# Sample rows projected token-major in four column tiles, transposed back, with joined pool steps

### Which function is being tuned?

```python
def _project(x, norm_w, w_in, q_norm_w, k_norm_w):
    z = _rms(x, norm_w) @ w_in              # 1024 -> 2304
    # z -> q 512 | k 128 | v 128 | gate_attn 512 | u 512 | gate_pool 512; q and k RMS-normed per head
...
def reference(...):
    # prompt: 16384 tokens; sample: 128 rows, one token each, with caches of 128 keys/values and 15 rows of u
    o_attn = softmax over window 128 with sinks (8 heads x 64, 2 kv heads)
    o_pool = ((trailing mean of u over 2/4/8/16) - u) @ w_pool[g] * pool_scale
    y = x + concat(o_attn * silu(g_a), o_pool * silu(g_p)) @ w_out
    # also returned: last keys, values and rows of u (prompt), caches shifted by the new row (sample)
```

### Which lines change?

The 16 sample rows, padded with zeros to 32, become the stationary operand. One step (`zt`) multiplies them with 16 feature blocks in four column tiles of the array, 512 columns each, and fills one bank token-major; a second (`zk`) does V and K in two column tiles. VectorE copies the first bank and ScalarE the second to SBUF (into the norm weights' tile, no longer read by then), and TensorE transposes them back (`tt`, `tk`). The square, copy and norm steps read the banks in their new layout. The new row of u and the new values are stored from the token-major copies, so `snu` leaves TensorE and VectorE. The four `spl` steps and the four `pp.s.g` steps become one each.

```diff
 PE order
-... z.3.6 z1.3.14@2 z.3.14 nrm.3.6@3 z1.s.0@1 z.s.0
-z1.3.2@3 z.3.2 nrm.s.0@0 z1.3.7@2 z.3.7 ga1.2.1@3 ga.2.1 nrm.3.7@0 ga1.2.2@1 ga.2.2 ga1.2.3@0 ga.2.3
-snu@2 pp.s.0@3 pp.s.1@1 pp.s.2@0 snk@2 ssc.0@3 pp.s.3@1 z1.3.8@0 ssc.1@2 z.3.8 out1.1.1.0@1 z1.2.9@3
+... z.3.6 z1.3.14@2 z.3.14 nrm.3.6@3 zt.s@1 zk.s@0 z1.3.2@3
+z.3.2 tk.s@0 z1.3.7@2 tt.s@1 z.3.7 ga1.2.1@3 ga.2.1 nrm.s.0@3 nrm.3.7@3 ga1.2.2@1 ga.2.2 ga1.2.3@0 ga.2.3 pps@3
+snk@2 ssc.0@3 z1.3.8@0 ssc.1@2 z.3.8 out1.1.1.0@1 z1.2.9@3
 ACT order
-... z.3.14 z.s.0 sgs z.3.2 nrm.s.0 z.3.7 nrm.3.7 ga.2.1 ga.2.2 ga.2.3 ssc.0
+... z.3.14 zk.s z.3.2 z.s.0 sgs z.3.7 ga.2.1 nrm.s.0 nrm.3.7 ga.2.2 ga.2.3 ssc.0
 DVE order
-... nq.3.6 spl.0 spl.1 spl.2 pd.3.0 nq.s.0 spl.3 nq.3.7 pd.3.2 snu pp.s.0 pp.s.1 pp.s.2 snk pp.s.3 ssc.0
+... nq.3.6 zt.s pd.3.0 spl nq.s.0 nq.3.7 pd.3.2 pps snk ssc.0
 build_program
-hTs = sb("hT2", [128, 8, NSMP], BF16)
+hTs = sb("hT2", [128, 8, 32], BF16)
+zst, zkv = nwb[:, 0:TT], nwb[0:64, TT:TT + 128]
 tensor engine, z1/z of the sample rows
-for i in range(9 * half, 9 * half + 9):
-    for k in range(8):
-        if i < 17:
-            h.matmul(bank[:, i * N:(i + 1) * N], win[:, SMPJ[i], k, :], H[:, k, :], ...)
-        else:
-            ins = h.matmul(bank[0:N, SMPV:SMPV + 128], H[:, k, :], win[:, V, k, :], ...)
+elif kind == "zt":
+    ...
+    for k in range(8):
+        for i in range(4):          # SMPJ = (Q0, U0, GA0, GP0)
+            ins = h.matmul(bank_of(step)[32 * i:32 * i + 32, :].rearrange("p (c d) -> p c d", c=4),
+                           hTs[:, k, :], win[:, SMPJ[i]:SMPJ[i] + 4, k, :], start=(k == 0),
+                           stop=(k == 7), tile_position=(0, 32 * i))
+elif kind == "zk":
+    ...
+    for k in range(8):
+        for i in range(2):
+            ins = h.matmul(bank_of(step)[32 * i:32 * i + 32, 0:128], hTs[:, k, :],
+                           win[:, (V, K)[i], k, :], ..., tile_position=(0, 32 * i))
+elif kind == "tt":
+    pe.wait_ge(s_dve, C.by_dve[("zt", SMP)])
+    for c in range(4):
+        ins = h.transpose(bank[:, c * 128:(c + 1) * 128], zst[:, c * 128:(c + 1) * 128], identf)
+elif kind == "tk":
+    pe.wait_ge(s_act, C.by_act[("zk", SMP)])
+    h.transpose(bank_of(step)[:, 0:64], zkv, identf[0:64, 0:64])
+elif kind == "pps":
+    pe.wait_ge(s_dTs, 1)
+    for g in range(4):
+        ins = h.matmul(bank_of(step)[:, g * N:(g + 1) * N], wpool[:, g, :], dTs[:, g, 0:N], ...)
 scalar engine
+elif kind == "zk":
+    h.activation(out=vsb[:], in_=bank_of(step)[0:N, 0:128], func=AF.Copy)
+    h.activation(out=zkv, in_=bank_of(step)[0:64, 0:128], func=AF.Copy)
 vector engine
+elif kind == "zt":
+    h.tensor_copy(out=zst, in_=bank_of(step)[:])
 sync engine, the new row of u
-h.dma_start(out=nps_d[:, 14, :], in_=usf)
+h.dma_start(out=nps_d[:, 14, :], in_=zst[32:32 + N, :])
```

More of the change, by code:

```diff
@@ L52 @@
 _CACHE = {}
-SMPJ = [K] + list(range(Q0, Q0 + 4)) + list(range(U0, U0 + 4)) + list(range(GA0, GA0 + 8))
-SMPV = 18 * NSMP
+SMPJ = (Q0, U0, GA0, GP0)
 ENGINES = ("PE", "ACT", "DVE", "POOL", "SP")
@@ L82 @@
         pv.1.5 nrm.3.0@3 sc.1.7 z.3.4 z1.3.17@1 pv.1.6 z.3.17 z1.2.0@3 pv.1.7 z.2.0 z1.3.16@2 z.3.16 nrm.2.0@0
-        z1.3.9@1 z.3.9 z1.3.3@2 z.3.3 z1.3.6@0 nrm.3.9@3 z.3.6 z1.3.14@2 z.3.14 nrm.3.6@3 z1.s.0@1 z.s.0
-        z1.3.2@3 z.3.2 nrm.s.0@0 z1.3.7@2 z.3.7 ga1.2.1@3 ga.2.1 nrm.3.7@0 ga1.2.2@1 ga.2.2 ga1.2.3@0 ga.2.3
-        snu@2 pp.s.0@3 pp.s.1@1 pp.s.2@0 snk@2 ssc.0@3 pp.s.3@1 z1.3.8@0 ssc.1@2 z.3.8 out1.1.1.0@1 z1.2.9@3
+        z1.3.9@1 z.3.9 z1.3.3@2 z.3.3 z1.3.6@0 nrm.3.9@3 z.3.6 z1.3.14@2 z.3.14 nrm.3.6@3 zt.s@1 zk.s@0 z1.3.2@3
+        z.3.2 tk.s@0 z1.3.7@2 tt.s@1 z.3.7 ga1.2.1@3 ga.2.1 nrm.s.0@3 nrm.3.7@3 ga1.2.2@1 ga.2.2 ga1.2.3@0 ga.2.3 pps@3
+        snk@2 ssc.0@3 z1.3.8@0 ssc.1@2 z.3.8 out1.1.1.0@1 z1.2.9@3
         nrm.3.8@2 z.2.9 out.1.1.0 z1.3.5@2 nrm.2.9@0 z.3.5 out1.1.1.1@1 out.1.1.1 spv@02 sc.2.0 fin_u@3
@@ L104 @@
         sc.1.4 z.2.14 ga.2.0 sc.1.5 z.3.1 sc.1.6 z.3.0 nrm.3.0 sc.1.7 z.3.4 z.3.17 z.2.0 z.3.16 nrm.2.0 z.3.9
-        z.3.3 nrm.3.9 z.3.6 nrm.3.6 z.3.14 z.s.0 sgs z.3.2 nrm.s.0 z.3.7 nrm.3.7 ga.2.1 ga.2.2 ga.2.3 ssc.0
+        z.3.3 nrm.3.9 z.3.6 nrm.3.6 z.3.14 zk.s z.3.2 z.s.0 sgs z.3.7 ga.2.1 nrm.s.0
+        nrm.3.7 ga.2.2 ga.2.3 ssc.0
         ssc.1 z.3.8 nrm.3.8 z.2.9 nrm.2.9 z.3.5 sc.2.0 sc.2.1 z.3.15 sc.2.2 sc.2.3 sc.2.4 sc.2.5 ga.3.0 sc.2.6
@@ L116 @@
         xh.16 mk.1.3 xh.17 pd.2.2 out.1.0.0 eb.1.1 pp.2.2 pp.2.0 out.1.0.1 mk.1.4 pd.2.3 mk.1.5 mk.1.6 pp.2.3
-        eb.1.2 nq.3.0 mk.1.7 eb.1.3 nq.2.0 nq.3.9 pd.3.1 nq.3.6 spl.0 spl.1 spl.2 pd.3.0 nq.s.0 spl.3 nq.3.7
-        pd.3.2 snu pp.s.0 pp.s.1 pp.s.2 snk pp.s.3 ssc.0 ssc.1 nq.3.8 out.1.1.0 nq.2.9 out.1.1.1 sepi fin_u
+        eb.1.2 nq.3.0 mk.1.7 eb.1.3 nq.2.0 nq.3.9 pd.3.1 nq.3.6 zt.s pd.3.0 spl nq.s.0 nq.3.7
+        pd.3.2 pps snk ssc.0 ssc.1 nq.3.8 out.1.1.0 nq.2.9 out.1.1.1 sepi fin_u
         mk.2.0 pd.3.3 out.s.0.1 mk.2.1 out.1.2.0 eb.2.0 out.1.2.1 mk.2.2 mk.2.3 out.1.3.0 eb.2.1 mk.2.4 mk.2.5
@@ L167, in __init__ @@
                 labels = [("sden",), ("sx",)]
+            elif kind == "tt":
+                labels = [("z", SMP, K)]
             else:
@@ L186, in __init__ @@
             kind = st[0]
-            if kind in ("z", "ga", "tr", "out", "ssc", "xt", "nrm", "pp", "kt", "hist", "snk", "snu", "fin_u"):
+            if kind in ("z", "ga", "tr", "out", "ssc", "xt", "nrm", "pp", "kt", "hist", "snk", "fin_u",
+                        "zt", "zk", "tt", "tk", "pps"):
                 self.filled[st] = len(self.filled) + 1
@@ L193, in __init__ @@
                 self.oblk.append((st[1], st[2]))
+        self.filled[("z", SMP, K)] = self.filled[("tt", SMP)]
         squared = [st[1:] for st in orders["ACT"] if st[0] == "z" and is_qk(st[2])]
@@ L196, in __init__ @@
         for st in orders["ACT"]:
-            if (st[0] == "z" and not is_qk(st[2])) or st[0] in ("ssc", "nrm", "ga"):
+            if (st[0] == "z" and not is_qk(st[2])) or st[0] in ("ssc", "nrm", "ga", "zk"):
                 self.by_act[st] = len(self.by_act) + 1
@@ L200, in __init__ @@
             kind = st[0]
-            if kind in ("out", "pp", "kt", "hist", "snk", "snu", "fin_u"):
+            if kind in ("out", "pp", "kt", "hist", "snk", "fin_u", "zt", "pps"):
                 self.by_dve[st] = len(self.by_dve) + 1
@@ L211, in __init__ @@
                 self.by_dve[("sx",)] = len(self.by_dve) + 1
+        self.by_dve[("tk", SMP)] = self.by_dve[("z", SMP, K)]
 class Queue:
@@ L317, in build_program @@
         pnb = sb("pnb", [16, 2, 4, NSMP], BF16)
-        vsf = sb("vsf", [16, 128])
+        zst, zkv = nwb[:, 0:TT], nwb[0:64, TT:TT + 128]
         vsb = sb("vsb", [16, 128], BF16)
@@ L389, in bank_of, with by_group @@
             return B[line.of[label]]
+        def by_group(bank):
+            return bank[:].rearrange("p (c i b) -> p c i b", c=4, i=4)
         def half_bank(label):
@@ L489, in _ @@
                                 rows_there(pe, n)
-                        for gi in range(9) if src == SMP else (1, 2) if (src, j) == (HALO, U0) else (j // 2,):
+                        for gi in (1, 2) if (src, j) == (HALO, U0) else (j // 2,):
                             pe.wait_ge(s_win[gi], 16)
                         bank_free(pe, ("z", src, j))
-                    if src == SMP:
-                        for i in range(9 * half, 9 * half + 9):
-                            for k in range(8):
-                                if i < 17:
-                                    h.matmul(bank[:, i * N:(i + 1) * N], win[:, SMPJ[i], k, :], H[:, k, :],
-                                             start=(k == 0), stop=(k == 7))
-                                else:
-                                    ins = h.matmul(bank[0:N, SMPV:SMPV + 128], H[:, k, :], win[:, V, k, :],
-                                                   start=(k == 0), stop=(k == 7))
-                    elif (src, j) == (HALO, U0):
+                    if (src, j) == (HALO, U0):
                         for g in range(2 * half, 2 * half + 2):
@@ L523, in _ @@
                         ins.then_inc(s_fill, 1)
+                elif kind == "zt":
+                    rows_there(pe, XSMP)
+                    pe.wait_ge(s_ones, 3)
+                    for gi in range(9):
+                        pe.wait_ge(s_win[gi], 16)
+                    bank_free(pe, step)
+                    for k in range(8):
[3 more added lines that the diff above has]
+                                           stop=(k == 7), tile_position=(0, 32 * i))
+                    ins.then_inc(s_fill, 1)
+                elif kind == "zk":
+                    rows_there(pe, XSMP)
+                    pe.wait_ge(s_ones, 3)
+                    pe.wait_ge(s_win[0], 16)
+                    bank_free(pe, step)
+                    for k in range(8):
+                        for i in range(2):
+                            ins = h.matmul(bank_of(step)[32 * i:32 * i + 32, 0:128], hTs[:, k, :],
```

(95 more changed lines are left out.)

### What did one profiled run look like?

The page is one execution under the profiler, slowest core; times in us unless marked ns, Lnnn a source line. Parts: engine busy times, 40 slices in busy tenths (PEclk is TensorE's granted clock), DMA queues, the critical chain, the costliest instruction groups (busy, mean ns, idle before and its releaser), DMA issues.

```text
span 268.8 us, 5382 instructions; the slowest of 8 cores (263.1 to 268.8 us)
## 1 busy us (share of the span) xinstructions
PE 248.1 (92%) x1763; PEld 122.0 (45%) x1763; DVE 148.1 (55%) x252; ACT 182.4 (68%) x277; POOL 85.9 (32%) x92
## 2 busy tenths in 40 slices
PE   5979899999899999999998799949999999999995
PEld 1446454555344444434454354534445444444442
DVE  1763443168768895333338992312614986875563
ACT  4646779889999896667798767725663748336900
POOL 2494000156715684300008634301404112212210
PEclk9988999999999999999999999977999999999999
DMA  6999999999996997600264984920002363951033
GB/s 160 300 205 211 199 213 153 166 230 212 300 236 115 195 301 192 135 4 0 88 81 106 130 226 77 141 40 0 2 7 78 92 222 103 260 202 80 1 160 156
DMA packets 24172, 38.84 MB, mean 144 GB/s; under 512 B 14800, under 2 KB 15344, under 8 KB 24001
## 3 DMA queue, kind: packets, MB, share of 16 engines
q1 hardware_dynamic: 19919, 27.50, 39.6%
q0 software_dynamic: 4080, 10.88, 22.3%
q10 hardware_dynamic: 146, 0.11, 0.2%
HBM read 34.67 MB, written 11.21 MB: 171 GB/s over the span
## 4 chain that ended last, share of the span: by engine, by line
PE 62%; DMA 11%; issue 8%; ACT 8%; DVE 6%; POOL 3%; ACTq 1%; SPq 0%; DVEq 0%; POOLq 0%
PE B L520 25%; PE B L624 14%; PE B L534 6%; DMA win<-w_in 4%; DMA hT<-hn 3%; PE BS L568 3%; DMA spf<-sp 3%; DVE hn L819 3%; PE BO L588 2%; PE B L544 2%; PE B L511 2%; ACT hn L718 2%; DVE dT L863 2%; PE B L497 1%; DMA xb<-xh 1%
## 5 line engine op out<-in xcount | busy, mean ns | idle before, releaser
L520 PE MATMUL B<-hT,win 128*128 128x512 bf16 x408 | 98.5, 384 | 0.8 <-DVE kTn L848 0.4
L624 PE MATMUL B<-wout,mixT 128*128 128x512 bf16 x256 | 61.5, 379 | 0.1
L520 PEld LDWEIGHTS B<-hT,win 128*128 128x128 bf16 x408 | 38.3, 99 | 43.8 <-issue 5.2
L1047 POOL TENSOR_TENSOR mixt<-og,sga 128x512 bf16<-128x512 f32 x16 | 22.3, 1393 | 80.6 <-DVE og L905 58.8
L790 ACT ACTIVATE PT<-BS 128x1024 bf16<-128x1024 f32 x32 | 32.7, 1023 | 21.7 <-PE BS L568 14.6
L1029 POOL TENSOR_TENSOR pta<-uT 128x527 f32<-128x527 f32 x16 | 17.9, 1116 | 77.3 <-ACT uT L759 35.4
L624 PEld LDWEIGHTS B<-wout,mixT 128*128 128x128 bf16 x256 | 23.3, 97 | 27.6 <-issue 3.2
L890 DVE TENSOR_TENSOR PT<-PT,cstf 128x1024 bf16<-128x1024 bf16 x32 | 25.4, 798 | 16.7 <-ACT PT L790 16.7
L534 PE MATMUL B<-win,hT 128*128 128x512 bf16 x128 | 30.4, 379 | 0.0
L848 DVE SCALAR_TENSOR_TENSOR qTn<-B,cstf,lnb 128x512 bf16<-128x512 f32 x16 | 12.0, 751 | 27.3 <-ACT lnb L784 27.2
L819 DVE SCALAR_TENSOR_TENSOR hn<-xb,st,nwb_s 128x1024 bf16<-128x1024 f32 x16 | 22.8, 1427 | 5.9 <-ACT st L724 5.5
(11 more groups left out here) (140 smaller groups left out, 298.3 us busy)
## 6 DMA issues: line engine op xcount, KB each, us to landing
xb<-xh SPq DMA_DIRECT2D x12, 512.0 KB, 7.1
yb<-xh SPq DMA_DIRECT2D x12, 512.0 KB, 6.5
y<-yb SPq DMA_DIRECT2D x12, 512.0 KB, 4.2
win<-w_in POOLq DMA_DIRECT2D x9, 512.0 KB, 19.7
xb<-xh POOLq DMA_DIRECT2D x4, 512.0 KB, 16.8
wout<-w_out POOLq DMA_DIRECT2D x8, 256.0 KB, 40.3
y<-xb SPq DMA_DIRECT2D x3, 512.0 KB, 2.6
nks<-ck SPq DMA_DIRECT2D x3, 256.0 KB, 4.3
```

Source lines behind the costliest of these rows:

```text
L520: ins = h.matmul(bank[:, 0:T], win[:, j, k, :], H[:, k, 0:T], start=(k == 0), stop=(k == 7))
L624: ins = h.matmul(bank[:], mixT[src % 2][:, m, b * 128:(b + 1) * 128], wout[:, m, nh * 512:(nh + 1) * 512], start=(m == 0), stop=(m == 7))
L1047: h.tensor_tensor(out=mixt[:], in0=og[:], in1=sga[:, b, :], op=ALU.mult).then_inc(s_mixa, 1)
```

### How fast was the old version?

| what | value |
|---|---|
| measured time, median of 3 runs | 269.84 us (269.04 to 270.36) |
| span of the profiled execution (slowest core, core 1) | 268.8 us |
| spans of cores 0 to 7 | 267.7, 268.8, 265.3, 266.2, 267.7, 263.1, 263.7, 265.3 us |
| PE busy | 248.1 us (92%), 1763 matmuls |
| ACT busy | 182.4 us (68%) |
| DVE busy | 148.1 us (55%) |
| POOL busy | 85.9 us (32%) |
| chain that ended last | PE 62%, DMA 11%, issue 8%, ACT 8%, DVE 6% |

### What was predicted before the run?

TensorE was taken to bound the kernel at the change; on core 1 savings of 5.3 (stretch), 1.6 (clock), 0.4 (state transposes) and 0.7 us (pool) sum to 8.0, elsewhere about 4. Forecast 263.0 us, range 260.5 to 266.5.

### What happened to the run time?

New time over old: 1.0097, so slower.

The changed kernel takes 272.66 us (median of 10 runs), the kernel before 270.18 us in runs of its own beside them. The ratio is 1.0097, with a 95% interval from 1.0064 to 1.0129: slower by about 1%, where 263.0 us were forecast. The ratios here compare fast runs only, so they differ a little from the ratio of the two medians; left out is one of these ten runs, 294.89 us, in which cores 0 to 3 ran at a lower granted clock.

A forecast was written before the change was run, and what follows sets the result against it.

The forecast's parts named there:

- Tiled projection: Sample projection on TensorE: 32 matmuls of 512 columns in four overlapping column tiles take about 1.8 us.
- V and K and the transposes: Sample projection: V and K take about 0.4 us, the five added transposes 0.5 us.
- The four transposes of the state row: State row of the samples on TensorE: these transposes fall away, 0.4 us less.
- I allow 0.6 us for a bank wait: Ahead of V and K: TensorE waits 0.6 us, since the norm chain freeing the bank has less time.
- The clock should stay up, 1.6 less: Matmuls behind the sample projection: TensorE no longer comes out at half clock, 1.6 us less.
- Joined pool steps: Pool steps of the sample rows: joining them saves the two waits between them, about 0.7 us.
- The pause of 3.95 us in the old projection: Core 1, between two runs of 16-column matmuls: no semaphore explains it; it is part of the 8.65 us replaced.
- The way to a slower kernel that the prediction named: Sample projection: pause moves later, column tiles run one after another (6.8 us), copies hold up banks: about 271 us; slower 0.03.
- Most of the gain should arrive: After the stretch to the end: TensorE is busy nearly throughout; a little off for ScalarE's exponentials and earlier transfers.

### Why was the prediction wrong?

The prediction held that TensorE bounds the stretch in which the sample rows are projected, that 144 short matmuls and a pause become about 2.7 us of column-tiled work and transposes with one short wait for a bank, and that TensorE's saving therefore reaches the end, 8 us on the slowest core and 4 us on cores without the pause: 263.0 us. Measured were 272.66 us against 270.18 us, a ratio of 1.0097 (1.0064 to 1.0129).

The main cause is the new order of steps with the banks it names, not the projection. The change placed the norm matmul of the sample rows behind a gate block and directly ahead of the next norm matmul, all three in one bank, while q and k of the sample rows hold two banks and a block of tile 3 holds the fourth. TensorE then waits for ScalarE to read the gate block (0.89 us), for its table load and logarithm (1.90 us), and for VectorE to free the next bank (0.67 us); with 0.72 us ahead of V and K and 0.86 us ahead of the first score step, 5.0 us in all on core 3. Behind the waits the clock falls. From the first matmul of the sample projection to the first score matmul of the sample rows, called the stretch below, core 3 took 19.69 us against 18.05 before. The waits beyond the 0.6 us allowed (4.4 us) and the half clock (1.7 us) make 6.1 us of it; without them it would be about 13.6 us, an estimate.

Putting this order of norm steps into the kernel before, with its old projection, made it 2.6% slower (276.34 against 269.71 us), with the same 0.89 and 1.90 us of waits and one bank free meanwhile. Changing only the order and banks of the changed kernel, so that V and K come one block later and 8 matmuls stand between the two norm matmuls, brought its ratio to the kernel before from 1.0097 to 0.9995 (0.9956 to 1.0033; 268.90 us), level with before.

- Tiled projection, forecast 1.8 us: right, 32 matmuls of 512 columns took 1.91 us, so the four tiles overlap. The Trainium skill, TensorEngine Tiling (Array Packing), section "Key Properties", says that different tiles can load weights and multiply in parallel; the trace agrees. Its section "PSUM Bottleneck" warns that after such a speedup emptying PSUM may become the limit; the trace shows TensorE waiting for banks of PSUM, but the bank was held by a chain of norm steps and not by a slow copy, and the same waits came with the old projection, so they do not come from that speedup.
- V and K and the transposes, forecast 0.4 and 0.5 us: somewhat small, 0.62 for the 16 matmuls, and 0.27 and 0.60 us for the five transposes. The four transposes of the state row fell away, as forecast (on core 3 before, the next matmul began 0.43 us after their start).
- "I allow 0.6 us for a bank wait": this step failed, and it is the main one. The wait meant, ahead of V and K, was 0.72 us, but it was the only one looked for. The new lists of steps stood in the diff, and walking the four banks through them would have shown the other three, 3.5 us, and the one ahead of the score step, 0.86 us.
- "The clock should stay up, 1.6 less": failed in its result. It does stay up through the tiled projection (granted 1.00), but falls to 1.2 GHz for part of the stretch behind the waits: 16 matmuls took 5.30 us on core 3, where they take 3.61 at 2.4 GHz. With the order altered so that 2.7 us of waits were left, spread over three places, the stretch of core 3 ran at 1.00, and on all eight cores it took 15.5 us.
- Joined pool steps, forecast 0.7 us: nothing came of it. The two waits (0.20 and 0.32 us) went, and the first score step now waits 0.86 us for the joined step's bank. With another bank for the score step, on top of the altered order, 0.23 us of that wait was left.
- The pause of 3.95 us in the old projection is gone, as forecast, and so is that of the other cores that had one. This is why the slowest core stood to gain more than the others. In the mean of the cores the stretch was 18.1 us before, though, not the 21.1 us of the core from which the sum was drawn up.
- The way to a slower kernel that the prediction named, about 271 us, had three conditions: the pause moves to a later place, the column tiles run one after another, and the copies before the transposes hold up the next banks. Only the last was near, with another holder of the bank (norm steps in place of copies); the other two did not come about, so the nearness of 271 to the 272.66 us measured is in part luck.
- "Most of the gain should arrive": only in part. In the kernel with the altered order the stretch was 2.6 us shorter than before (15.5 against 18.1 us), and the measured time was merely equal. Five of its eight cores wait 0.5 to 2.2 us in a later stage for a transposing transfer, and all of them 0.3 us for GpSimd's product, which none did before; on three of its cores the clock falls once near 203 us, in a stage where before it fell on one core. What makes the transfers late is open.

The profiled execution of the change has its slowest core, 5, about 4 us late before the stretch is reached: ScalarE there waits 1.98 us for an input block at 27 us, and 8 matmuls at 33.5 us take 3.62 us, twice their full-clock time. The lists of steps are the same there in both kernels, and other executions have other slowest cores; that the change has no part in this delay is likely, not tested.

### What carries over to other kernels?

When a change makes one engine's work shorter, what it did under that work becomes visible: write down which bank each step holds and until which reader is done, and look for a bank that the list passes straight from one reader to the next, even where another is free. Between a step that must go through another engine and the next step that needs its bank, leave at least as much independent work as that engine's chain takes, table load included. And take a sum from the mean of the cores as well as from the slowest, because a core that was slow by a pause is replaced by the next one.

### What did the runs show of the hardware?

- A table load of ScalarE took 1.28 us and the logarithm began 0.02 us behind it; but the load began only when the matmul that the logarithm reads was done (idle 0.48 us, ended by it), so its full length lay in the wait. The Trainium skill, ScalarE: Activation LUTs, section "What ACT_TABLE_LOAD costs", gives about 1283 ns for the load, as here, and 1380 ns of drain besides; no such time shows between these two instructions, nor ahead of a load that waits for nothing (at 174.42 us, 0.01 us behind the end of the ACTIVATE ahead of it).
- Four column tiles with a 32-column stationary operand gave 1.91 us for 32 matmuls of 512 columns, 60 ns each, against 216 ns for one at full width (8 in a row step by 1.73 us). The first came 0.31 us after the start of the norm matmul ahead of it, where full-width matmuls come 0.22 us after it.
- 136 matmuls of 16 columns with a weight load each ran in 3.58 us on a core without a pause, 26 ns each, and such a run was broken by a pause of 1.5 to 3.95 us on five of eight cores (0 to 4), with no semaphore behind it. With the same matmuls and only the steps behind them reordered, the profiled execution had the pause on cores 0, 2, 5, 6 and 7 (1.5 to 2.3 us), so it is not bound to a core.
- Behind waits of 0.89, 1.90 and 0.67 us (0.46 us on two cores) with little work between them, the next 16 matmuls took 4.95 to 6.18 us on the eight cores of the changed kernel, against 3.61 us at full clock. With three waits of 0.9 us, further apart (the altered order), no core had slow matmuls in that stretch, and on three cores the granted clock was 1.000 over the whole execution.
